# Second block, first layer: the whole mixer of tile 0 placed beside the last tile of gathers, input chunks loaded once per tile

### What does this kernel compute?

```python
def hybrid_mixer(xn, positions, w_in, b_f, q_norm, w_uq, kv_norm, w_ukv, fox_out_norm, mla_out_norm, w_o):
    proj = xn @ w_in                       # (256, 1960): fq, fk, fv, f_logit, c_q, c_kv, k_rope
    fq, fk, fv, f_logit, c_q, c_kv, k_rope = jnp.split(proj, offs, axis=-1)
    log_f_cum = jnp.cumsum(log_sigmoid(f_logit + b_f), axis=1)
    fox = causal_block_attention(fq, fk, fv, log_f_cum)                 # 8 heads of 64
    fox = rms_norm_2(fox, fox_out_norm)
    q = rms_norm_2(c_q, q_norm) @ w_uq                                  # 8 heads of 64 + 32, rotary on the 32
    kv = rms_norm_2(c_kv, kv_norm) @ w_ukv                              # 8 heads of 64 (keys) + 64 (values)
    mla = rms_norm_2(causal_block_attention(q, k, v), mla_out_norm)     # k: nope part and rotary(k_rope)
    return jnp.concatenate([fox, mla], axis=-1) @ w_o

def second_block(x, ...):
    h = x
    for l in range(2):
        h = h + hybrid_mixer(rms_norm_2(h, attn_norm[l]), ...)
        h = h + hierarchical_moe(rms_norm_2(h, ffn_norm[l]), ...)       # 32 experts, 2 per token
    return rms_norm_2(h, final_norm)
```

### What does the change do?

Tile 0's whole first mixer, up to the transposed rows that enter its output product (`byT`), moves between the slots of the last tile: keys, values, low-rank products, both attentions and the output norm. Behind the last slot only tile 1's mixer is left. The input chunks are loaded twice, once for tile 0 during the slots and once for tile 1 (chunks 3 and 1 near the last slots, chunk 0 when the last buffer pair is free, chunk 2 when `rest` of tile 1 is done), since the places that tile 0 uses are given on. The first output chunk is loaded near the last slots too. Tile 0's output product with it comes before the last sums are read, the one with the second output chunk before tile 1's rows are transposed. The constants and the parameters of the mixer are made and loaded earlier, and tile 0 has scratch of its own. Layer 1 of the second block keeps its order.

```diff
-REST_AT = 71
-QUERIES_AT = 80
 PIECES = 8
+B_ROWS_AT = 14
+REST_AT, FQ_AT, FK_AT, FV_AT = 16, 24, 35, 44
+LOW_RANK_AT = 43
+UQ_AT, UKV_AT = (52, 53), (54, 55)
+FSC_AT, MSC_AT = (56, 57), (67, 68)
+QMT_AT, KMT_AT = 63, 64
+FPT_AT, FPV_AT, MPT_AT, MPV_AT = 72, 75, 82, 85
+BYT_AT = 102
...
-for _l in range(DEPTH):
-    CHUNKS += [(("bin", _l, 3), 0), (("bin", _l, 0), 2), (("bin", _l, 1), 1), (("bin", _l, 2), 3),
-               (("bout", _l, 0), 0), (("bout", _l, 1), 7)]
+CHUNKS += [(("bin", 0, 3, 0), 2), (("bin", 0, 0, 0), 0), (("bin", 0, 1, 0), 2), (("bin", 0, 2, 0), 0),
+           (("bout", 0, 0), 0), (("bin", 0, 3, 1), 2), (("bin", 0, 1, 1), 1), (("bin", 0, 0, 1), 3), (("bin", 0, 2, 1), 2),
+           (("bout", 0, 1), 7),
+           (("bin", 1, 3), 0), (("bin", 1, 0), 2), (("bin", 1, 1), 1), (("bin", 1, 2), 3), (("bout", 1, 0), 0), (("bout", 1, 1), 7)]
...
-                for b in range(2):
-                    if name == ("bin", 0, 2 - b):
-
-                        sp.wait_ge(expert_added, max(n for n in range(len(BUF)) if BUF[n] // 2 == 2 + b) + 1)
+                if name == ("bout", 0, 0):
+
+                    sp.wait_ge(expert_added, len(BUF) - RING)
+                if name in (("bin", 0, 1, 1), ("bin", 0, 0, 1)):
+
+                    sp.wait_ge(expert_added, max(n for n in range(len(BUF)) if PAIR_SLOTS[BUF[n] // 2 - 2] == CH[name][1]
+                                                 and BUF[n] >= RING // 2) + 1)
                 if CH[name][3] is not None:
                     used(sp, CH[name][3])
-                if name[0] == "bin" and name[2] == 0 and name[1] > 0:
+                if name == ("bin", 1, 0):
 
                     sp.wait_ge(down_done, name[1] * NBX)
...
-                    used(sp, ("bin", l, 1))
-                    expert(l * NE, 0)
-                    used(sp, ("bin", l, 2))
-                    expert(l * NE + 1, 1)
+                    if l:
+                        used(sp, ("bin", l, 1))
+                        expert(l * NE, 0)
+                        used(sp, ("bin", l, 2))
+                        expert(l * NE + 1, 1)
...
+                    if l == 0:
+                        used(sp, ("bin", l, 2, 1))
+                        expert(l * NE, 0)
+                        expert(l * NE + 1, 1)
                     arrived(sp, ("mpv", l, 1))
                     expert(l * NE + 2, 2)
-                    arrived(sp, ("byT", l, 0, 1))
+                    if l:
+                        arrived(sp, ("byT", l, 0, 1))
...
-                        if l == DEPTH - 1 and tt == 1 and j == 40:
-                            arrived(pool, ("s", 1, 1, 2))
-                            first_params_of_b(0)
+                        if l == DEPTH - 1 and tt == 1:
+                            if j == 1:
+                                arrived(pool, ("h2T", 1, 1, 1))
+                                first_params_of_b(0)
+                                constants_of_b()
+                            if j == 6:
+                                low_rank_weights(0, low_rank_loaded)
+                            if j == 80:
+                                arrived(pool, ("fsc", 0, 0, 1))
+                                out_gains(0, out_gain_loaded)
 
             last_params_of_b(0)
+            arrived(pool, ("mpT", 0, 0, 1))
             params([(FINAL, row(final_norm_2, P))])
...
-                if j == 68:
+                if j == B_ROWS_AT:
                     turn_rows("bhT", 0, 0)
                 if j == REST_AT:
                     taken(pe, ("bhT", 0, 0, 1))
                 if REST_AT <= j < REST_AT + PIECES:
-                    rows_by(("rest", 0, 0), "bin", 0, 0, 3, REST, False, j - REST_AT, PIECES)
-                if QUERIES_AT <= j < QUERIES_AT + PIECES:
-                    queries_of(0, 0, j - QUERIES_AT, PIECES)
+                    rows_by(("rest", 0, 0), ("bin", 0, 3, 0), 0, REST, True, j - REST_AT, PIECES)
+                if FQ_AT <= j < FQ_AT + PIECES:
+                    heads_by(("fq", 0, 0), ("bin", 0, 0, 0), 0, True, j - FQ_AT, PIECES)
+                if FK_AT <= j < FK_AT + PIECES:
+                    heads_by(("fk", 0, 0), ("bin", 0, 1, 0), 0, True, j - FK_AT, PIECES)
+                if j == LOW_RANK_AT:
+                    turn_low_rank(0, 0, 0)
+                if FV_AT <= j < FV_AT + PIECES:
+                    rows_by(("fv", 0, 0), ("bin", 0, 2, 0), 0, 512, True, j - FV_AT, PIECES)
+                if j in UQ_AT:
+                    queries_up(0, 0, UQ_AT.index(j))
+                if j in UKV_AT:
+                    keys_up(0, 0, UKV_AT.index(j))
+                if j == FSC_AT[0]:
+                    pe.wait_ge(decay_ready, 1)
+                    taken(pe, ("fk", 0, 0))
+                if j in FSC_AT:
+                    score_bank("f", 0, 0, FSC_AT.index(j), fox_score, fox_decay(DECAY0))
+                if j == QMT_AT:
+                    taken(pe, ("ukv", 0, 0, 1))
+                    pe.wait_ge(mla_ready, 2)
+                    turn_mla("qmT", 0, 0)
+                if j == KMT_AT:
+                    turn_mla("kmT", 0, 0)
+                if j == MSC_AT[0]:
+                    taken(pe, ("kmT", 0, 0, 1))
+                if j in MSC_AT:
+                    score_bank("m", 0, 0, MSC_AT.index(j), first_mla_score)
+                if j == FPT_AT:
+                    turn_attention("f", 0, 0, S_B0)
+                if j == FPV_AT:
+                    taken(pe, ("fv", 0, 0))
+                    values_of("f", 0, 0, first_turned, fox_value)
+                if j == MPT_AT:
+                    turn_attention("m", 0, 0, S_M0)
+                if j == MPV_AT:
+                    values_of("m", 0, 0, first_turned, first_mla_value)
+                if j == BYT_AT:
+                    turn_rows("byT", 0, 0)
                 slot_add(1, 1, j)
...
+            def tile1_of_first():
+                product_out(0, 0, 0, False)
+                pe.wait_ge(sums_read, 2 * TT * DEPTH)
+                keep_busy(4)
+                turn_rows("bhT", 0, 1)
+                taken(pe, ("bhT", 0, 1, 1))
+                rows_by(("rest", 0, 1), ("bin", 0, 3, 1), 1, REST, True)
+                heads_by(("fk", 0, 1), ("bin", 0, 1, 1), 1, True)
+                heads_by(("fq", 0, 1), ("bin", 0, 0, 1), 1, True)
+                turn_low_rank(0, 1, 1)
+                for c in range(2):
+                    queries_up(0, 1, c)
+                for c in range(2):
+                    keys_up(0, 1, c)
+                pe.wait_ge(decay_ready, 2)
+                scores_of("f", 0, (1,), fox_score, fox_decay(DECAY1))
+                pe.wait_ge(mla_ready, 4)
+                turn_mla("qmT", 0, 1)
+                turn_mla("kmT", 0, 1)
+
+                def mla_score(to, h, tt, nk):
+                    pe.matmul(to[:, 0:P], QMT[0:DK, h, P:T], KMT0[0:DK, h, :], start=True, stop=True)
+                    return pe.matmul(to[:, P:T], QMT[0:DK, h, P:T], KMT[0:DK, h, P:T], start=True, stop=True)
+
+                def mla_value(kt, h):
+                    return KV[:, 1, h, HD:2 * HD] if kt else V0[:, h, :]
+
+                def turned(kt, h):
+                    return PT1[:, kt, h, :]
+
+                taken(pe, ("kmT", 0, 1, 1))
+                scores_of("m", 0, (1,), mla_score)
+                rows_by(("fv", 0, 1), ("bin", 0, 2, 1), 1, 512, True)
+                turn_attention("f", 0, 1, S_B1)
+                taken(pe, ("fv", 0, 1))
+                values_of("f", 0, 1, turned, fox_value)
+                turn_attention("m", 0, 1, S_M[1])
+                values_of("m", 0, 1, turned, mla_value)
+                product_out(0, 0, 1, False)
+                turn_rows("byT", 0, 1)
...
-                if j == 48:
-                    angles()
-                if j == 50:
-                    reduced(SIN, 0.0, 0.0)
-                if j == 56:
-                    reduced(COS, 0.25, pi / 2)
-                if j == 62:
+                if j == 4:
                     ask_root()
-                if j == 67:
+                if j == 11:
                     dve.wait_ge(params_loaded, 16 * 4)
                     gained(0, AN[0], rows_ready)
-                if j == REST_AT + PIECES + 7:
+                if j == 12:
+                    angles()
+                if j == 14:
+                    reduced(SIN, 0.0, 0.0)
+                if j == 16:
+                    reduced(COS, 0.25, pi / 2)
+                if j == 32:
                     rest_copied(0, 0)
+                    low_rank_squares(0)
+                if j == 37:
+                    low_rank_scaled(0)
+                    key_ropes(0)
+                    decays_of_first(0)
+                if j == 61:
+                    query_ropes(0)
+                if j == 66:
+                    scored_by("f", 0, 0, S_B0, MX, NM, HD ** -0.5, causal)
+                if j == 76:
+                    arrived(dve, ("fpT", 0, 0, 1))
```

(230 more changed lines are left out.)

627 lines of the change are left out of this document (339 added, 288 removed).

### Where does the old version spend its time?

How to read it: one execution, slowest core, us unless ns; L and a number is a source line. 1 busy time by engine, 2 the same in 40 slices (tenths; PEclk the granted TensorE clock), 3 DMA queues, 4 the chain that set the end, 5 groups by cost and what they waited for, 6 DMA issues and landing times. The chain is left out here.

```text
span 2464.2 us, 28620 instructions
## 1 busy us (share of the span) xinstructions
PE 2140.0 (87%) x9044; PEld 1120.6 (45%) x9044; DVE 1238.2 (50%) x2854; ACT 781.1 (32%) x2244; POOL 1005.9 (41%) x1111
## 2 busy tenths in 40 slices
PE   5988988778888878898978779779999998999997
PEld 2444554233333434444634224236755546665553
DVE  1355589875545485575685764433522223332222
ACT  2232334233435334353343344332310002421101
POOL 1015666776667656666667677740010000000000
PEclk8989999889999989999999899999899999989999
DMA  9979999999999999999999999993359995327997
GB/s 375 362 294 411 404 407 400 409 406 409 408 405 409 405 365 405 394 383 405 405 409 407 406 409 409 409 358 137 137 195 417 418 417 202 137 103 305 418 417 308
DMA packets 237153, 879.76 MB, mean 357 GB/s; under 512 B 23432, under 2 KB 30088, under 8 KB 214496
## 3 DMA queue, kind: packets, MB, share of 16 engines
q0 software_dynamic: 149648, 544.01, 55.8%
q1 hardware_dynamic: 87376, 334.20, 34.3%
HBM read 877.07 MB, written 1.05 MB: 356 GB/s over the span
## 5 line engine op out<-in xcount | busy, mean ns | idle before, releaser
L2330 DVE CUSTOM_DVE_ANT_0 arena<-arena,PS 128x1024 f32<-128x1024 f32 x512 | 625.2, 1221 | 504.9 <-DMA arena<-in_peer_u_dram,IDX 479.8
L992 POOL DMA_INDIRECT arena<-in_peer_v_dram,IDX x512 | 486.7, 951 | 303.8 <-PE PS L1618 175.8
L1618 PE MATMUL PS<-arena,JK 128*128 128x512 f32 x1024 | 505.2, 630 | 115.0 <-ACT JK L1153 112.5
L1618 PE MATMUL PS<-arena 128*128 128x512 f32 x1024 | 504.2, 630 | 102.7 <-ACT arena L1153 85.2
L989 POOL DMA_INDIRECT arena<-in_peer_u_dram,IDX x512 | 490.6, 958 | 237.5 <-issue 132.8
L1618 PEld LDWEIGHTS PS<-arena,JK 128*128 128x128 f32 x1024 | 190.4, 198 | 380.7 <-issue 353.1
L1618 PEld LDWEIGHTS PS<-arena 128*128 128x128 f32 x1024 | 192.2, 200 | 361.5 <-issue 331.9
L1140 ACT ACTIVATE ACTV<-DOT 128x1 f32<-128x1 f32 x512 | 102.8, 201 | 761.5 <-DVE DOT L2330 761.2
L2042 PE MATMUL PS<-arena,HT 128*64 128x256 f32 x2048 | 235.1, 382 | 11.3 <-DMA arena<-in_w_up_dram 6.6
L2042 PEld LDWEIGHTS PS<-arena,HT 128*64 128x64 f32 x2048 | 148.4, 137 | 87.9 <-issue 17.0
L1148 ACT ACTIVATE GACT<-ACTV,GATE 128x1 f32<-128x1 f32 x512 | 150.8, 295 | 19.9 <-DVE GATE L2318 2.2
(11 more groups left out here) (396 smaller groups left out, 2003.5 us busy)
## 6 DMA issues: line engine op xcount, KB each, us to landing
arena<-in_w_gate_dram SPq DMA_DIRECT2D x64, 1024.0 KB, 17.0
arena<-in_w_up_dram SPq DMA_DIRECT2D x64, 1024.0 KB, 19.2
arena<-in_w_down_dram SPq DMA_DIRECT2D x64, 1024.0 KB, 20.4
arena<-in_w_ada_dram SPq DMA_DIRECT2D x16, 2048.0 KB, 12.1
arena<-in_w_in_dram SPq DMA_DIRECT2D x11, 2048.0 KB, 19.4
arena<-in_peer_wq_dram SPq DMA_DIRECT2D x10, 2048.0 KB, 19.0
mod<-in_w_ada_dram SPq DMA_DIRECT2D x8, 2048.0 KB, 9.1
arena<-in_w_out_dram SPq DMA_DIRECT2D x6, 2048.0 KB, 18.8
```

The costliest lines, as they stand in the source:

```text
L992: pool.indirect_dma_start(out=GV[b], out_offset=None, in_=v_rows, in_offset=off).then_inc(v_loaded[b], 16)
L1618: last = pe.matmul(PO[:, half, :], DIAG[n % DIAGS], GV[BUF[n]][:, half * 512:(half + 1) * 512], start=(j == 0), stop=False, skip_group_che ...
L2330: dve.tensor_tensor_reduce(GU[BUF[n]], GU[BUF[n]], HP[tt].rearrange("p b n -> p (b n)"), 1.0, 0.0, ALU.mult, ALU.add, DOT[:, s:s + 1]).the ...
```

### What were the times without the change?

| | |
|---|---|
| median time of 3 runs | 2462.77 us (2458.35 to 2464.19) |
| profiled execution, its own time | 2466.16 us |
| its span | 2464.2 us |
| PE, DVE, ACT, POOL busy over the span | 87%, 50%, 32%, 41% |
| DMA moved | 879.76 MB, mean 357 GB/s |
| end of the last slot's sum, start of the last sums' read | 1651.3 us |
| first expert matmul of layer 0 of the second block | 1815.2 us |

### Faster or slower?

New time over old: 0.9891, so faster.

The kernel became faster: 2432.62 us (median of 4 runs, 2429.24 to 2436.17) against 2461.94 us before (median of 4), 29.3 us less; the ratio is 0.9891, 95% interval 0.9875 to 0.9906. The profiled execution took 2436.17 us, its span is 2434.4 us.

The account below looks back on a forecast made before the run. The prediction took the DMA to limit the last tile's gathers and TensorE the stage behind them. 50 us removed less 6 for waits is 44 saved; with 20 added for bytes, -24 us gives 2439 us, range 2424 to 2457.

Parts of the forecast that it names:

- TensorE limits the stage behind the gathers: From 1651 us, behind the gathers: TensorE, busy 106.7 of 113 us, is the limit; the DMA share is 0.34.
- The saving of 50 us before waits are taken off: Behind 1651 us, one tile instead of two: keys 7, values 7, low-rank products to attention 22, output products 14 us.
- The stretch from the low-rank products to the end of attention: Behind the gathers, 1702.9 to 1763.2 us: tile 0 has well under half, about 22 us, which is removed.
- The two output products: Tile 0's, 7.1 us each: move into waits during the last sums and tile 1's output norm, 14 us saved.
- 6 us given back to new waits: Behind the gathers: one tile's work hides fewer VectorE and ScalarE waits, and waits slow what follows; 6 us taken back.
- 8.0 MB at 408 GB/s cost 20 us beside the gathers: Before 1651 us, where the DMA limits: three added input chunk loads and the first output chunk add 20 us.
- The engines' new work is absorbed, nothing charged: Beside the last tile's gathers: new work fits the engines' idle time, eight row buffers absorb pauses; 0 us charged.
- The strongest way to the other side: Beside the gathers: tile 0's 50 us of chained work stretches them besides the 20 us, about 2489 us; slower had 0.07.

### Why was the prediction right, and where its terms were off?

The main cause: tile 0's mixer left a stage that TensorE limits, and that stage became 47.4 us shorter (163.9 to 116.5 us); the stage that took the mixer in, limited by the DMA, became about 18 us longer. (With its work unchanged the first of these took 159.9 and 161.5 us in two other profiles, so some 4 of the 47.4 us vary from profile to profile.) The forecast was 44 saved against 20 paid, 2439 us; the kernel took 2432.62. Both terms came out near their size, in part by luck: in each, errors of opposite sign cancelled.

**TensorE limits the stage behind the gathers.** Right, and shown: with two products there computed twice, 14.0 us more of TensorE's work, the stage took 13.9 us longer. TensorE's idle time in it is 9.1 us of 116.5.

**The saving of 50 us before waits are taken off.** The keys gave 6.7 us (14.05 to 7.38) and the values 6.9 (13.90 to 7.03), as said. The stretch from the low-rank products to the end of attention, put at 22 us, gave 28.5 (60.2 to 31.7, the two products that now lie in it taken out). That is the term that was sized too small: besides tile 0's share it held 30 dummy matmuls (3.57 us), and value products at half the clock, 6.96 us for 32 of them before and 3.76 now. The clock is the part that varies: with the same work the stretch took 57.0 and 58.6 us in two other profiles, which would make the term 25.3 to 26.9. The two output products, put at 14 us, gave less: one fills the wait during the last sums, where tile 1's first product (`rest`) now starts 9.6 us behind the last slot instead of 8.4, and the other runs in the wait for tile 1's output norm, where dummy matmuls ran before. The part behind the attention got 14.6 us shorter; with the 7 us that now lie within the attention and the 1.2 us ahead of `rest` taken off, 6.5 us are left. With both put back, and the dummy matmuls with them, the stage took 10.1 us longer. Too much here and too little there cancel: 6.7, 6.9, 28.5 and 6.5 are 48.6 us.

**6 us given back to new waits.** This step failed: at most 1 us was given back, 48.6 by the terms against 47.4 measured. TensorE's idle time fell from 11.3 to 9.1 us, and its longest wait in the stage is 1.3 us. One tile's products, 7 us each (key and query back to back, the value product behind the scores), still leave no long wait for the chains over VectorE and ScalarE.

**8.0 MB at 408 GB/s cost 20 us beside the gathers.** The sum of the stage came out (17.6 us by the end of the last sum; 19.7 counted from the slot 32 ahead of the last tile, which came about 2 us earlier in the changed kernel's profile), but it is made up otherwise. In that stretch 6.5 MB more were moved (184.3 against 177.9), 15.8 us at 409 GB/s, and the other 3.9 us are DMA time lost, of which the next point tells. Fewer bytes and a loss that wasn't charged happen to make up the 20. Of the chunks, SyncE's queue had moved 6.2 MB more by then; the rest landed behind the last sum, where the DMA share is 0.47 and none of TensorE's waits is for a load. The change also issues 1.8 MB of parameters among the gathers that used to be issued right behind the last one. That isn't an added cost by the last sum: there GpSimd's queue had moved 170.1 MB before and 170.3 now. Bytes that are truly added are paid: with 2.1 MB more of such parameters loaded early, the slots of the kernel before came 4.8 us later, and with two more chunks, 4.2 MB, 10.4 us. The Trainium skill, "HBM Reference", section "Specifications (TRN2)", puts a core that streams alone near 425 GB/s; here the gathers with chunk loads beside them ran at 409 and the expert stage at 417 to 418, so the trace agrees within 4%.

**The engines' new work is absorbed, nothing charged.** Wrong as a step, and small in the sum only because the two costs overlap. From 1420 to 1510 us TensorE is busy 85.7 of 90 us (74.6 before), and the DMA falls to 394 GB/s, 3.3 us lost. GpSimd, which issues the gathers, waits there for TensorE to free row buffers, 15.6 us in 20 waits where it was 1.5 in 5 (waited for, us in total, times, longest us; changed kernel first):

```profile
POOL arena L1114 <- PE PS L1822: 15.6, 20, 5.0
```

```profile
POOL arena L992 <- PE PS L1618: 1.5, 5, 0.3
```

With seven eighths of the added chunk loads taken away and all the work kept, the gathers still ended 12.3 us later than before: 3.1 us for the bytes that were left, 9.2 us of DMA time lost, 8.4 of them in that window. With the loads in place only 3.9 us are lost. So part of the chunk loads runs in holes that the engines' work makes: 5.2 MB of them, 12.7 us by the rate, cost 7.4 us on top of the work. How the holes divide among the engines stays open. Leaving out about 9 us of TensorE's products there brought back 2.2 us of the slots' delay, little more than profiles of the same gathers differ, so TensorE alone isn't shown to be the answer, and the chains of VectorE and ScalarE weren't tried by themselves.

**The strongest way to the other side**, that all of tile 0's 50 us of chained work stretches the gathers besides the bytes, to 2489 us: beside the loads it happened for about 4 us only.

### What carries over to other kernels?

Work moved from a stage that one engine limits into a stage that the DMA limits is paid mostly in bytes (15.8 of 19.7 us here), not in its own time: sum the bytes at the measured rate, and count only those that weren't moved there before. A load issued so late that it lands behind the DMA-bound stage is not paid there. Work and loads that move in together can cost less than the sum of both (12.7 us of loads for 7.4 here), because loads run while the engines hold the gathers back. Where the engines' work fills nearly every slot, look at the DMA's rate in just that window: a fall from 409 to 394 GB/s shows a cost that the busy shares of the whole stage (263 of 302 us) hide.

### What did the runs show of the hardware?

The same 32 value products took 6.96 us before and 3.76 us with the change. In the first case the granted clock was 0.51, the lower of the two levels (1.2 of 2.4 GHz), behind a TensorE wait of 1.95 us; in the second it was 1.00, with no wait ahead of them. Two other kernels with the old order have the same wait of 1.95 us there, and their 32 products took 4.93 us at a mean granted clock of 0.74 (four more chunk loads) and 6.35 us at 0.56 (parameters loaded early). Windows of these stretches, before and with the change:

```profile
1739.90:1746.60 6.70, 6.70 (x32) 6.70 (x33) 1.98 (x4) 4.08 (x14) 0.00 (x0) 0.51 0.00 0
```

```profile
1729.70:1733.50 3.80, 3.80 (x36) 3.77 (x35) 0.56 (x2) 2.08 (x3) 0.00 (x0) 1.00 1.00 416
```

Near the end of the gathers the slots' sums are 4.1 us apart instead of 2.56 (timeline of PE, changed kernel). Two chunk loads are under way there, issued at 1639.2 and 1639.6 us and landed 19.3 and 31.6 us later, and 1.2 MB of parameters on GpSimd's queue:

```profile
1642.35 1.95 PE L1822 MATMUL PS<-arena 128*128 128x512 f32 x4 [0.62 <-ACT arena L1270]
1644.89 1.96 PE L1822 MATMUL PS<-arena 128*128 128x512 f32 x4 [0.59 <-ACT arena L1270]
1649.23 1.96 PE L1822 MATMUL PS<-arena 128*128 128x512 f32 x4 [2.38 <-ACT arena L1270]
1653.31 1.96 PE L1822 MATMUL PS<-arena,JK 128*128 128x512 f32 x4 [2.13 <-ACT JK L1270]
```

A queue of loads on SyncE thus takes a share from the gathers while it runs, and doesn't wait behind them. The Trainium skill, "DMA: Bandwidth & Descriptors", section "Queues, rings and completion order", says that a DMA engine takes turns among the queues that have work; these rows agree.
